# Sums of squares of the input's tiles moved from TensorE to GpSimd

## The diff under test

The four blocks of row sums on TensorE and ScalarE's copy behind them are gone. GpSimd now begins by adding the two halves of each part of x_sq, adding these up over the four parts, and adding the last two tiles into x_sum. TensorE's sum over the partitions stands behind ("q", 3, 0) instead, two "q" and two "p" units later. As NORM_STEP moves, the norm factors that hang on it move as well.

```diff
--- before.py
+++ after.py
@@ -110,8 +110,7 @@
 AT = {unit: i for i, unit in enumerate(UNITS)}
 
 
-SQUARES_AT = (AT["q", 0, 3], AT["q", 1, 1], AT["q", 1, 3], AT["q", 2, 1])
-NORM_STEP = AT["q", 2, 2]
+NORM_STEP = AT["q", 3, 0]
 ROW_STEP = AT["q", 3, 1]
 HALF = BATCHES // 2
 BATCH_EVERY = 5
@@ -364,7 +363,7 @@
         gain_in, b_made, row_ready = sem("gain_in"), sem("b_made"), sem("row_ready")
         x_hi, x_lo, x_summed, dil_made = sem("x_hi"), sem("x_lo"), sem("x_summed"), sem("dil_made")
 
-        x_squared, rows_summed = sem("x_squared"), sem("rows_summed")
+        x_squared = sem("x_squared")
         hi_ready, lo_ready, piece_done, heavy_done = (
             sem(n) for n in ("hi_ready", "lo_ready", "piece_done", "heavy_done"))
         rs_sum, rs_var, rs_root, rs_ready = (sem(n) for n in ("rs_sum", "rs_var", "rs_root", "rs_ready"))
@@ -618,18 +617,9 @@
                                     gt[:, e, ri, NST * gh:NST * gh + NST], u_all[:, g, :], start=True, stop=True)
                     mm.then_inc(w_made, 1)
 
-            def sum_row_squares(i):
+            def sum_position_squares():
 
                 pe.wait_ge(ones_set, 1)
-                pe.wait_ge(x_squared, i + 1)
-                for k in range(4):
-                    mm = nc.tensor.matmul(ps[32 * k:32 * k + 32, 7, :], ones[:, 0:32], x_sq[i][:, k, :], start=i == 0,
-                                          stop=i == 3, tile_position=(0, 32 * k))
-                if i == 3:
-                    mm.then_inc(rows_summed, 1)
-
-            def sum_position_squares():
-
                 pe.wait_ge(x_summed, 1)
                 nc.tensor.matmul(ps[:, 7, :], ones[:, :], x_sum[:, :], start=True, stop=True).then_inc(rs_sum, 1)
 
@@ -715,9 +705,6 @@
                     heavy_quarter(*unit[1:])
                 else:
                     own_piece(unit[1])
-                for i in range(4):
-                    if s == SQUARES_AT[i]:
-                        sum_row_squares(i)
                 if s == NORM_STEP:
                     sum_position_squares()
                 if hop_at(s) is not None:
@@ -891,9 +878,6 @@
                     nc.scalar.activation(prm[:, 6, :], prm[:, 4, :], ACT.Exp)
                     nc.scalar.activation(prm[:, 9, :], prm[:, 7, :], ACT.Sin)
                     nc.scalar.activation(prm[:, 10, :], prm[:, 8, :], ACT.Sin).then_inc(par_act, 1)
-                if s == SQUARES_AT[3]:
-                    act.wait_ge(rows_summed, 1)
-                    nc.scalar.activation(x_sum[:, :], ps[:, 7, :], ACT.Copy, scale=1.0 / 32).then_inc(x_summed, 1)
                 if hop_at(s) is not None:
                     table_copy(hop_at(s))
                 for c in range(2):
@@ -1268,6 +1252,15 @@
             tt, ts = nc.gpsimd.tensor_tensor, nc.gpsimd.tensor_scalar
 
 
+
+            total = x_sq[0][:, 0:2, :]
+            for i in range(4):
+                pool.wait_ge(x_squared, i + 1)
+                link(tt(x_sq[i][:, 0:2, :], x_sq[i][:, 0:2, :], x_sq[i][:, 2:4, :], ALU.add))
+                if i:
+                    link(tt(total, total, x_sq[i][:, 0:2, :], ALU.add))
+            tt(x_sum[:, :], total[:, 0, :], total[:, 1, :], ALU.add).then_inc(x_summed, 1)
+
             pool.wait_ge(par_dve, 2)
             pool.wait_ge(b_in, 16)
             quot = [prm[:, i, :].unsqueeze(2).broadcast_to([P, PAIRS, CH]) for i in (15, 16)]
```

## The program it belongs to

```python
def rms_norm(x, gain):
    xf = x.astype(jnp.float32)
    y = xf * lax.rsqrt(jnp.mean(xf * xf, axis=-1, keepdims=True) + EPS)
    return (y * gain.astype(jnp.float32)).astype(x.dtype)

def hybrid_layer(x, norm_mix_pre, w_in, ...):     # x: (1, 512, 2048) float32
    h = rms_norm(x, norm_mix_pre)
    q, k, v, u, gate_a, gate_s = jnp.split(h @ w_in, IN_SPLITS, axis=-1)
    ...
```

## Where the time went without the edit

| | before |
|---|---|
| timed runs, median (range) | 882.85 us (882.3 to 912.64) |
| profiled execution, its own time | 881.66 us |
| span of its slowest core, core 6 | 880.1 us |
| spans and mean granted clock, cores 0 to 3 | 855.7 to 861.1 us, 0.977 to 0.980 |
| spans and mean granted clock, cores 4 to 7 | 873.2 to 880.1 us, 0.946 to 0.950 |
| TensorE matmuls busy | 716.3 us, 81% |
| VectorE, ScalarE, GpSimd busy | 203.0, 119.8, 91.6 us |
| weight queue | 264.81 MB, 91.9% of the DMA engines' span |
| chain that ended last | TensorE 44%, waits in the DMA queue 38%, DMA 7%, VectorE 6% |

### Its profile

One profiled execution on the slowest core, in us unless ns is written; L12 is line 12 of the kernel. 1 busy time (PEld: TensorE's weight loads), 2 busy tenths in 40 slices (PEclk: granted clock), 3 DMA queues, 4 the chain that ended last, 5 costly groups with the idle time before them and its releaser, 6 DMA issues.

```text
span 880.1 us, 9592 instructions; the slowest of 8 cores (855.7 to 880.1 us)
## 1 busy us (share of the span) xinstructions
PE 716.3 (81%) x3368; PEld 345.8 (39%) x3368; DVE 203.0 (23%) x444; ACT 119.8 (14%) x194; POOL 91.6 (10%) x104
## 2 busy tenths in 40 slices
PE   5999999999999979999996966676656666667664
PEld 4655556555565446656333322222211121112112
DVE  3552301065485881203114000000000000000002
ACT  4631111201122022213001100000000000000001
POOL 0048433500322000000002000000000000000001
PEclk9888888899999999999997999999999999999997
DMA  8968899699989997799999999999999999999991
GB/s 205 326 219 286 274 248 318 215 294 308 250 271 305 299 341 241 233 337 346 345 326 342 343 351 336 335 345 348 337 337 342 342 345 332 340 346 346 333 322 55
DMA packets 48814, 267.52 MB, mean 304 GB/s; under 512 B 13824, under 2 KB 14336, under 8 KB 17408
## 3 DMA queue, kind: packets, MB, share of 16 engines
q1 hardware_dynamic: 47616, 264.81, 91.9%
q10 hardware_dynamic: 1152, 2.10, 0.6%
HBM read 264.26 MB, written 2.62 MB: 303 GB/s over the span
## 4 chain that ended last, share of the span: by engine, by line
PE 44%; SPq 38%; DMA 7%; DVE 6%; issue 2%; ACT 1%; DVEq 0%; ACTq 0%
SPq L475 36%; PE ps L569 18%; PE ps L530 18%; DMA raw<-w 5%; DMA u_d<-u_st 2%; SPq L459 1%; PE ps L606 1%; DMA raw<-x_t 1%; PE ps L616 1%; PE ps L591 1%; PE ps L565 1%; PE ps L695 1%; DVE s_t L1148 1%; DVE scan_t L1143 1%; PE ps L511 1%
## 5 line engine op out<-in xcount | busy, mean ns | idle before, releaser
L569 PE MATMUL ps<-raw,h_st 128*64 128x512 f32 x704 | 170.3, 608 | 86.3 <-DMA raw<-w 80.4
L569 PEld LDWEIGHTS ps<-raw,h_st 128*64 128x64 f32 x704 | 51.0, 138 | 197.5 <-issue 197.4
L569 PE MATMUL ps<-raw,f_st 128*64 128x512 f32 x352 | 85.0, 601 | 46.6 <-DMA raw<-w 46.6
L530 PE MATMUL ps<-a_both,heavy_high 128*128 128x512 f32 x352 | 120.6, 426 | 0.1
L569 PE MATMUL ps<-raw,h_dil 128*64 128x512 f32 x416 | 106.7, 654 | 1.6 <-DMA raw<-w 1.6
L530 PEld LDWEIGHTS ps<-a_both,heavy_high 128*128 128x128 f32 x352 | 69.8, 205 | 30.4 <-issue 17.9
L940 DVE TENSOR_TENSOR heavy_low<-raw,heavy_high 128x512 fp32r<-128x512 f32 x64 | 47.2, 755 | 116.4 <-ACT heavy_high L750 114.2
L530 PE MATMUL ps<-a_both,heavy_low 128*128 128x512 f32 x176 | 73.0, 415 | 0.0
L569 PEld LDWEIGHTS ps<-raw,f_st 128*64 128x64 f32 x352 | 25.2, 136 | 104.3 <-issue 104.3
L1016 DVE TENSOR_TENSOR f_st<-ps,act_t 128x256 f32<-128x256 f32 x11 | 4.7, 425 | 245.1 <-ACT act_t L805 245.1
L569 PEld LDWEIGHTS ps<-raw,h_dil 128*64 128x64 f32 x416 | 29.2, 146 | 58.5 <-issue 58.4
(11 more groups left out here) (184 smaller groups left out, 572.6 us busy)
## 6 DMA issues: line engine op xcount, KB each, us to landing
raw<-w SPq DMA_DIRECT2D x227, 1024.0 KB, 32.5
raw<-wh SPq DMA_DIRECT2D x15, 1024.0 KB, 11.6
raw<-x_t SPq DMA_DIRECT2D x3, 1024.0 KB, 14.4
u_d<-u_st ACTq DMA_DIRECT2D x8, 256.0 KB, 9.1
u_all<-u_d SPq DMA_DIRECT2D x16, 128.0 KB, 8.0
raw<-wh SPq DMA_DIRECT2D x4, 256.0 KB, 7.5
raw<-x_t SPq DMA_DIRECT2D x4, 256.0 KB, 7.3
raw<-w SPq DMA_DIRECT2D x4, 256.0 KB, 25.6
```

The lines of the kernel that those rows point to most:

```text
L530: mm = nc.tensor.matmul(ps[:, t, :], st, mv, start=first and i == 0, stop=last and i == 2)
L569: mm = nc.tensor.matmul(o[rows, :], own(kt), w[:, k, :], start=first and k < 2, stop=last and k >= 2)
```

## A guess before measuring

TensorE was taken to bound the first third and the weight stream the part behind 500 us, tied by the buffers. 882.85 less 4.8 us gave 878.05; with a little kept back, 878.5 us, range 871 to 885.

## Measured

The edit cost 0.71% of the run time.

| | before | after |
|---|---|---|
| median of 20 runs (range) | 882.87 us (880.01 to 912.64) | 888.7 us (886.05 to 917.96) |
| ratio to before, 95% interval | | 1.0071 (1.0051 to 1.0091) |
| profiled execution, its own time | 881.66 us | 886.48 us |
| span of core 6 | 880.1 us | 884.9 us |
| VectorE, GpSimd busy | 203.0, 91.6 us | 218.7, 110.0 us |

The change made the kernel 5.8 us slower, where 4.4 us faster was forecast and 885 us was the top of the range. A second comparison of the same two kernels, in which before took 882.37 us, gave 1.005 (1.0035 to 1.0065). The ratios are taken from the undisturbed executions alone, so they can differ a little from those of the medians.

What follows compares the result with a forecast made beforehand.

Steps and rivals of the forecast that it cites:

- the cost of the additions to VectorE: From 20 to 45 us, GpSimd's additions, about 19.5 us, fall where VectorE is busiest; the sum held no slowdown of VectorE.
- 4.8 us of row sums: TensorE's four blocks of row sums, 1.19 us each, go; the time saved early should reach the end.
- rival: Additions slow VectorE by half where busiest, low parts come late, TensorE stalls about 7 us: 885 us; no own chance given.
- kept back 0.45 us: A little of the saving held back for what the weight stream may swallow where already full, giving 878.5 us.
- x_sum stood at 43.9 us, as forecast (43): GpSimd's x_sum stands at about 43 us, 50 with a backlog; TensorE wants it at about 66, so isn't held up.
- the later norm factors: Norm factors come some 7 us later, but their first readers come behind 80 us.

## Review

### Why the prediction was wrong

The forecast was 878.5 us, from 871 to 885, a gain of 4.4 us. Measured were 888.7 us, a loss of 5.8.

**The main cause: GpSimd's additions hold up VectorE, and VectorE starves TensorE.** The eight additions put into the otherwise unchanged kernel, with their result thrown away, made it 1.17% slower (874.39 us beside 864.62), more than the whole change did (0.71% and 0.5%, on chips with a lower granted clock). While they run, an operation of VectorE with two inputs in SBUF takes 2.3 to 2.8 us in place of 0.65 to 0.69; the splits that TensorE needs (the low parts of the weights) come late, it waits 10.8 us on core 6 between 20 and 45 us, where it waited 0.1 before, and loses another 2.8 us to the lower clock behind the waits. Fills that read nothing, 23.0 us in all where the additions took 19.2, left VectorE at 2.74 us for four operations, and additions cut into quarters held each for 1.15 us and not 2.3. So for these operations it is GpSimd's reading that holds VectorE up, and the wait is for the operation under way. The Trainium skill, "SBUF — State Buffer", section "Who interferes with whom", states this: a VectorE instruction with two SBUF inputs contends with a GpSimd instruction that reads SBUF, and not with one that only writes it, and the ports that the two engines share are an exclusive lock. The trace of the additions (2.3 us each beside additions of 2.36 to 2.69) and that of the fills (two-input operations of the old length) agree.

**The step that failed: the cost of the additions to VectorE.** The sum, 882.85 less 4.8 us of row sums, had no term for it. The prediction saw the collision, but only as its rival, with VectorE slowed by half and a stall of TensorE of 7 us, which gave 885. The factor was 3.3 (9.09 us against 2.74 for the x tiles) to 4.2 (2.83 against 0.68 for h_dil; 5.21 against 1.29 for the first splits), and the stall 10.8 us, with 2.8 us of low clock behind it that no term stood for. A half was a guess, and the profile before held a better number. At 54 us, where GpSimd's first operations stood beside splits of VectorE on core 6, the two rows were:

```profile
54.24 1.31 POOL L1276 TENSOR_TENSOR ptmp<-prm,b_raw 128x512 f32<-128x512 f32 x1 [53.55 <-DVE prm L1093]
```

```profile
54.82 2.75 DVE L940 TENSOR_TENSOR heavy_low<-raw,heavy_high 128x512 fp32r<-128x512 f32 x2 [0.18 <-ACT heavy_high L750]
```

Two splits took 2.75 us there and 1.29 us at 24.83 us with GpSimd idle. Each lasted as long as one GpSimd operation of 512, 1.3 us; additions of twice the size were to be expected to double that, to some 2.6 us, and in the kernel before fourteen VectorE operations of this kind stand between 24 and 37 us.

**A slowdown in per cent hides who waits.** The rival's 7 us are about half of the 14.91 us for which VectorE was busy between 20 and 45 us. But VectorE works in order, and the splits stand behind the tiles of x: the second pair was done at 32.9 us before and at 45.1 us after, 12 us late, with TensorE through its own work at 38.5 us.

**The saving of 4.8 us was counted in full.** The blocks did cost 1.19 us each. With them gone and only one addition left the kernel took 864.78 us beside 864.62 (0.9997, 0.9985 to 1.001): at the full clock (granted clock 1.00 from 20 to 45 us) no saving of over 0.15% is left. TensorE waits for weights instead, which arrive no earlier. The DMA share of 0.98 between 20 and 45 us stood in the profile before; the prediction took the share of 0.74 behind 45 us for the stage and kept back 0.45 us. At the lower clock, where TensorE had waited for 0.1 us in that stretch, the saving wasn't measured alone. That the change costs 0.5 to 0.7% there, and its additions 1.17% at the full clock, would fit a part being saved; this is argued and not shown, as the change itself ran on no chip with the full clock and its additions alone on none with the lower one.

**What held.** GpSimd took 24 us from its first addition to its last and x_sum stood at 43.9 us, as forecast (43); TensorE didn't wait for it. No cost of the later norm factors shows: they stood as late in the kernel with one addition left, which took 0.9997 of the time of before, and none of TensorE's waits there is for them.

### What to carry to other kernels

Before work is given to an idle GpSimd, list what VectorE does in that stretch with two inputs in SBUF, and price each such operation at the length of one GpSimd operation, not at a percentage; then ask who waits for the last of them in VectorE's order. Shorter GpSimd operations hold each VectorE operation for less (1.15 us in place of 2.3), but more of them are held; that the kernel gains by it isn't shown, since with the additions in quarters it took 1.0053 of the time of before, and with whole ones 1.0071 and 1.005, on other chips. A fill leaves two-input operations alone, but not every small one with a single input (0.90 us in place of 0.18). When additions are moved, the reader of their result has to move as far: put behind 50 us they made TensorE wait 3.9 us for x_sum. A saving on the busiest engine may be worth nothing in a stretch where something else is full: read the DMA share of that very stretch, and at the clock that the cores really get.

### What the runs showed of the hardware

GpSimd was hardly slowed by the collision while VectorE's operations were stretched by 3.3 or more: additions of 1,024 elements took 2.35 to 2.69 us beside VectorE and 2.34 to 2.35 us where it was idle (the late additions at 67.6 and 70.1 us). Cut into operations of 256 they were slowed as well, 1.1 us each beside VectorE and 0.71 us near the end. Fills of 1,024 elements, about 1.05 us each, left VectorE's two-input operations at 0.65 to 0.69 us, yet on each of the eight cores one TENSOR_SCALAR of 32 columns beside the last fill took 0.38 to 1.00 us in place of 0.18.

A wait of TensorE of 6.1 us was followed by matmuls at the lower level of its clock, 1.2 GHz (granted clock 0.50), for about 5 us, on a chip with a granted clock of 0.97 to 0.98 as well. On core 6 of the changed kernel 10.8 us of waits were followed by 2.8 us lost in this way. With the additions alone, on core 3, two waits of 8.1 us together were followed by some 4 us lost: five trios of matmuls took 5.11 us and four took 5.25, where a trio takes 0.69 at the full clock.
